# A fourth weight buffer in the first pass, and weight conversions at earlier units

**Profile.** How to read it: one execution, slowest core, us unless ns; L and a number is a source line. 1 busy time by engine, 2 the same in 40 slices (tenths; PEclk the granted TensorE clock), 3 DMA queues, 4 the chain that set the end, 5 groups by cost and what they waited for, 6 DMA issues and landing times.

```text
span 1509.6 us, 26833 instructions; the slowest of 8 cores (1487.1 to 1509.6 us)
## 1 busy us (share of the span) xinstructions
PE 1261.1 (84%) x8286; PEld 632.7 (42%) x8436; DVE 961.9 (64%) x1918; ACT 734.1 (49%) x1322; POOL 233.8 (15%) x266
## 2 busy tenths in 40 slices
PE   3656684798799999887888998997999998976996
PEld 2333432344344444443344444443555444433442
DVE  1544545266746577758589577767687667776745
ACT  1454633473355445744555446743665336734530
POOL 1220102021000022140233121210000221210001
PEclk9889787899999999999999999999999999998999
DMA  9799199949468898355486545233334337342433
GB/s 159 148 224 236 63 153 203 196 92 244 147 168 199 219 233 229 126 182 175 157 269 224 184 166 147 109 144 135 112 120 143 136 116 231 113 140 99 166 141 112
DMA packets 67516, 247.53 MB, mean 164 GB/s; under 512 B 10242, under 2 KB 31874, under 8 KB 44882
## 3 DMA queue, kind: packets, MB, share of 16 engines
q1 hardware_dynamic: 54706, 201.92, 39.7%
q0 software_dynamic: 12672, 43.88, 19.2%
HBM read 237.34 MB, written 61.50 MB: 198 GB/s over the span
## 4 chain that ended last, share of the span: by engine, by line
PE 55%; DVE 15%; DMA 12%; issue 9%; ACT 6%; SPq 1%; POOL 1%; DVEq 1%; ACTq 0%; POOLq 0%
PE pb L640 29%; PE pb L647 13%; PE pb L966 7%; DMA sb_wbuf<-W 4%; DMA sb_wbuf<-Wb 4%; DMA Wb<-sb_wbuf 2%; DVE sb_stat L1242 2%; SPq L1694 1%; PE pb L657 1%; DMA sp_kb<-kx 1%; DVE sb_xe L1342 1%; DVE sp_x L1427 1%; DVE sp_x L1249 1%; DVE sp_rg L1425 1%; DVE sb_S L1380 1%
## 5 line engine op out<-in xcount | busy, mean ns | idle before, releaser
L640 PE MATMUL pb<-sp_ke,sb_wbuf 128*128 128x512 bf16 x1365 | 316.9, 382 | 5.9 <-ACT sp_ke L1184 1.8
L640 PEld LDWEIGHTS pb<-sp_ke,sb_wbuf 128*128 128x128 bf16 x1408 | 134.3, 98 | 154.1 <-issue 8.9
L647 PE MATMUL pb<-sb_wbuf,sb_xTb 128*128 128x512 bf16 (+1 forms) x554 | 130.0, 382 | 17.9 <-DMA sb_wbuf<-Wb 16.5
L647 PE MATMUL pb<-sb_wbuf,sp_xTb 128*128 128x512 bf16 (+1 forms) x549 | 129.4, 379 | 8.9 <-DVE sp_bufA L1437 7.0
L1342 DVE TENSOR_TENSOR sb_xe<-sb_xe,sb_masks 128x512 bf16<-128x512 bf16 x136 | 67.1, 510 | 91.2 <-ACT sb_xe L1110 89.1
L1204 ACT ACTIVATE sp_rg<-pb 128x512 f32<-128x512 f32 x88 | 52.6, 598 | 134.9 <-PE pb L640 128.2
L1079 ACT ACTIVATE sb_tg<-pb 128x512 f32<-128x512 f32 x108 | 64.2, 595 | 92.9 <-PE pb L647 82.5
L640 PE MATMUL pb<-sb_xTb,sb_wbuf 128*128 128x512 bf16 x404 | 100.8, 405 | 8.4 <-DMA sb_wbuf<-Wb 5.3
L647 PE MATMUL pb<-sb_wbuf,sp_kb 128*128 128x512 bf16 x337 | 86.0, 399 | 24.9 <-ACT sp_kb L1165 11.9
L966 PE MATMUL pb<-sb_wbuf,sb_xe 128*128 128x512 bf16 x439 | 100.3, 384 | 4.6 <-DMA sb_wbuf<-W 2.3
L640 PE MATMUL pb<-sp_xTb,sb_wbuf 128*128 128x512 bf16 x405 | 96.5, 390 | 3.7 <-DMA sb_wbuf<-Wb 1.4
(11 more groups left out here) (271 smaller groups left out, 2184.4 us busy)
## 6 DMA issues: line engine op xcount, KB each, us to landing
sb_wbuf<-Wb SPq DMA_DIRECT2D x116, 1024.0 KB, 5.8
sb_wbuf<-W POOLq DMA_DIRECT2D x29, 1024.0 KB, 12.1
Wb<-sb_wbuf SPq DMA_DIRECT2D x29, 1024.0 KB, 11.0
sb_xe<-xtok SPq DMA_DIRECT2D x34, 256.0 KB, 5.2
y<-sp_x SPq DMA_DIRECT2D x16, 512.0 KB, 2.9
Wb<-W POOLq DMA_DIRECT2D x5, 1024.0 KB, 17.1
sp_bufA<-s SPq DMA_DIRECT2D x10, 512.0 KB, 4.5
hs<-sp_bufA SPq DMA_DIRECT2D x10, 512.0 KB, 4.8
```

Of the source, the lines that this page charges most:

```text
L640: ins = pe.matmul(pb[b][:, 0:n], lhsT=w[:, k, c4 * 128:(c4 + 1) * 128], rhs=rhs(k), start=(k == 0), stop=(k == 7))
L647: ins = pe.matmul(pb[b][0:m, a:512], lhsT=lhs(k), rhs=w[:, k, a:512], start=(k == 0), stop=(k == 7))
```

**Timings so far.**

- median of three runs: 1509.19 us (1506.43 to 1510.49)
- profiled execution: 1510.63 us, span 1509.6 us (core 0, the slowest)
- spans of the cores: 1487.1 to 1509.6 us
- mean granted TensorE clock: 0.941 to 0.954
- TensorE busy: 1261.1 us (84% of the span)
- VectorE busy: 961.9 us (64%)
- ScalarE busy: 734.1 us (49%)
- GpSimd busy: 233.8 us (15%)
- DMA moved: 247.53 MB, mean 164 GB/s
- chain that ended last: TensorE 55%, VectorE 15%, DMA 12%, issue 9%, ScalarE 6%

**Computes.**

```python
def trunk_layer(x, attn_fn, hgrn_fn, conv_buf, lb, w_in_l, norm_g_l, w_out_l, ...):
    qa, ka, va, hq, hf, hi, hg, ga, gb = split_columns(x @ w_in_l)
    o_attn, attn_state = attn_fn(qa, ka, va)               # window 128, meta tokens, sinks
    q, k, v, log_f = hgrn_gates(hq, hf, hi, lb)            # f = lb + (1-lb) sigmoid(hf)
    o_hg, hg_state = hgrn_fn(q, k, v, log_f)               # gated linear recurrence
    o_hg = rms_norm(o_hg, norm_g_l).astype(x.dtype) * jax.nn.silu(hg)
    merged = jax.nn.sigmoid(ga) * o_attn + jax.nn.sigmoid(gb) * o_hg
    x = layer_norm(DEEPNORM_ALPHA * x + merged @ w_out_l, ln1_g_l, ln1_b_l)
    ffn_out, conv_state = conv_ffn(x, conv_buf, w_up_l, conv_w_l, conv_b_l, w_down_l)
    x = layer_norm(DEEPNORM_ALPHA * x + ffn_out, ln2_g_l, ln2_b_l)
```

**Patch.** Pass 0 gets a fourth weight buffer, in SBUF that its own layout left free, so units are loaded up to three ahead there (`SLOTS`, `PREV` and `NEXT` say which buffer a unit takes, which unit had it before, and at which unit the next load is issued). The first three unit loads of the kernel become four. In pass 0 the meta rows and value rows of the key-value unit come between the log steps instead of behind them. The five conversions are issued at the first five units of pass 1 instead of at its fourth to eighth. The masks are loaded at a later unit. Sample scores rotate over four PSUM banks instead of two. `rsd` of pass 0 takes its own buffer.

```diff
--- before.py
+++ after.py
@@ -131,8 +131,7 @@
             put_f(st, 0)
             put_f(st, 1)
             put(st, *ku)
-            weave(st, [[k] for k in kd], ln_steps(0))
-            put(st, *vu, *kv)
+            weave(st, [[kd[0]], [kd[1], *vu], *[[k] for k in kv]], ln_steps(0))
         else:
             dense = [[(st, k)] for k in kv] + f_unit(st, 2) + f_unit(st, 3)
             back = ln_steps(0)
@@ -333,14 +332,18 @@
 
 ORDER = step_order()
 UNITS = [(st, s[1]) for st, s in ORDER if s[0] == "unit"]
-SLOT = {su: i % NWB for i, su in enumerate(UNITS)}
+FIRST = sum(st == 0 for st, _ in UNITS)
+SLOTS = [i % (NWB + 1) if i < FIRST else (FIRST + 1 + i) % NWB for i in range(len(UNITS))]
+PREV = [max([p for p in range(i) if SLOTS[p] == n], default=None) for i, n in enumerate(SLOTS)]
+SLOT = dict(zip(UNITS, SLOTS))
+NEXT = {p + 1: i for i, p in enumerate(PREV) if p is not None}
 INDEX = {su: i for i, su in enumerate(UNITS)}
 GATES = [(st,) + s for st, s in ORDER if s[0] in ("hg", "gb", "ga")]
 GATE = {g: n for n, g in enumerate(GATES)}
 ITEMS = [(st,) + s[1:] for st, s in ORDER if s[0] == "sc"]
 ITEM = {it: n for n, it in enumerate(ITEMS)}
 CONVERTED = list(range(U_UP, U_UP + 10, 2))
-CONVERT = dict(zip([(1, ("unit", u)) for u in (U_F + 2, U_F + 3, U_Q, U_Q + 1, U_HI)], CONVERTED))
+CONVERT = dict(zip([(1, ("unit", u)) for u in (U_F, U_F + 1, U_KV, U_F + 2, U_F + 3)], CONVERTED))
 CAST = {(0, u) for u in range(U_HG)} | {(1, u) for u in range(U_HG, NU_W) if u not in CONVERTED}
 XT = [(st, s[1]) for st, s in ORDER if s[0] == "mrg"]
 XTN = {sj: n for n, sj in enumerate(XT)}
@@ -442,7 +445,7 @@
 
         pb = [es.enter_context(nc.psum_tensor(f"pb{i}", [128, 512], F32)) for i in range(8)]
         ptv = [pb[i][:, :].bitcast(BF16) for i in range(8)]
-        RING_D, RING_C, RING_M, RING_K, RING_N, RING_ALL = (0, 1, 2), (3, 4), (5, 6, 7), (3,), (4, 5, 6, 7), tuple(range(8))
+        RING_D, RING_C, RING_M, RING_K, RING_N, RING_S, RING_ALL = (0, 1, 2), (3, 4), (5, 6, 7), (3,), (4, 5, 6, 7), (3, 4, 5, 6), tuple(range(8))
 
         ident = sb("ident", [128, 128], BF16)
         ones_bf = sb("ones_bf", [128, 64], BF16)
@@ -556,7 +559,8 @@
             Q["qq"] = bufA[:, 2048:3584].rearrange("p (h m t) -> p h m t", h=8, t=192)
             Q["k_dT"] = bufA[:, 3584:5632].rearrange("p (k t) -> p k t", t=256)
             Q["keT"] = ss("kb", [128, 8, 640], BF16)
-            ss("gap0", [128, 6656], BF16)
+            wbuf.append(ss("wbuf3", [128, 8, 512], BF16))
+            ss("gap0", [128, 2560], BF16)
             xmT = ss("xmT", [128, 8, 32], BF16)
             ss("gap1", [128, 512], BF16)
             Q["ke"] = ss("ke", [128, 5, 8, 128], BF16)
@@ -751,19 +755,19 @@
                 kc = kTc[k]
                 for h2 in range(2):
                     hs = slice(h2 * 64, (h2 + 1) * 64)
-                    b = fill(RING_C, ("ss", k, "new", h2), G["eS"], k, "new", h2)
+                    b = fill(RING_S, ("ss", k, "new", h2), G["eS"], k, "new", h2)
                     pe.matmul(pb[b][:, :], lhsT=kTn[hs, k, :], rhs=q[hs, 4 * k:4 * k + 4, 128:256], start=True, stop=True
...
@@ -1282,6 +1286,8 @@
                     dve.wait_ge(*G["eb"].at(st, h))
                     if h == 0 and st > 0:
                         dve.wait_ge(*G["S32"].at(st - 1, 3, 7))
+                    if h == 0 and st == 1:
+                        dve.wait_ge(*G["wst3"].at(U_HI))
                     if h == 0 and st == SSTATE + 1:
                         for q in range(12, 16):
                             dve.wait_ge(*G[f"hs{S_BUF[q]}"].at(q))
@@ -1424,7 +1430,7 @@
                         dve.wait_ge(*G["mrg"].at(*XT[XTN[st, j] - 1]))
                     dve.tensor_tensor(out=o1, in0=om, in1=late("TA", st, j), op=ALU.mult)
                     dve.wait_ge(*G["rsd"].at(st, j))
-                    dve.scalar_tensor_tensor(out=x1, in0=x1, scalar=rsd[j][:], in1=late("G", st, j), op0=ALU.mult, op1=ALU.mult).then_inc(*G["mrg2"].up(st, j))
+                    dve.scalar_tensor_tensor(out=x1, in0=x1, scalar=rsd[j if st else 4][:], in1=late("G", st, j), op0=ALU.mult, op1=ALU.mult).then_inc(*G["mrg2"].up(st, j))
                     dve.wait_ge(*G["mrg2"].at(st, j))
                     if XTN[st, j] > 1:
                         dve.wait_ge(*G["tr_m"].at(*XT[XTN[st, j] - 2]))
@@ -1530,8 +1536,8 @@
             def load(i):
                 st, u = UNITS[i]
                 n = SLOT[st, u]
-                if i >= NWB:
-                    before = UNITS[i - NWB]
+                if PREV[i] is not None:
+                    before = UNITS[PREV[i]]
                     sig, key = W_DONE.get(before, (G["v"], ()))
                     pool.wait_ge(*sig.at(*key))
                     if before in CAST:
@@ -1558,9 +1564,10 @@
                 q0, q1 = qcols(st)
                 if kind == "unit":
                     i = INDEX[st, s[1]]
-                    if i + NWB - 1 < len(UNITS) and UNITS[i + NWB - 1] in CAST and i > 0:
-                        load(i + NWB - 1)
+                    if i in NEXT and UNITS[NEXT[i]] in CAST:
+                        load(NEXT[i])
                     if st == 0 and s[1] == U_Q + 1:
+                        pool.dma_start(out=masks[:], in_=masks_d.rearrange("i p q -> p i q")).then_inc(*G["c_masks"].dma())
                         load_x(1)
                     if st == 0 and s[1] == U_HI:
                         load_cache(0)
@@ -1603,9 +1610,9 @@
                     m = s[1]
                     n = XTN[st, m]
                     pool.wait_ge(*G["ssq"].at(st, m))
-                    pool.tensor_scalar(out=rsd[m][:], in0=ssq[n % 2][:, 0:1], scalar1=4.0 / 1024.0, scalar2=16.0 * RMS_EPS, op0=ALU.mult, op1=ALU.add).then_inc(*G["rsd0"].up(st, m))
+                    pool.tensor_scalar(out=rsd[m if st else 4][:], in0=ssq[n % 2][:, 0:1], scalar1=4.0 / 1024.0, scalar2=16.0 * RMS_EPS, op0=ALU.mult, op1=ALU.add).then_inc(*G["rsd0"].up(st, m))
                     pool.wait_ge(*G["rsd0"].at(st, m))
-                    pool.tensor_tensor(out=rsd[m][:], in0=rsd[m][:], in1=nhalf[:], op=ALU.pow).then_inc(*G["rsd"].up(st, m))
+                    pool.tensor_tensor(out=rsd[m if st else 4][:], in0=rsd[m if st else 4][:], in1=nhalf[:], op=ALU.pow).then_inc(*G["rsd"].up(st, m))
                 elif kind == "sbp":
                     q = s[1]
                     if q == 0:
@@ -1628,8 +1635,8 @@
             pool.affine_select(out=ident[:], in_=ident[:], pattern=[[-1, 128]], compare_op=ALU.is_equal, fill=0.0, base=0,
                                channel_multiplier=1).then_inc(*G["ident"].up())
             load(2)
+            load(3)
             pool.dma_start(out=xmT[:], in_=xmT_d[:, :, :]).then_inc(*G["c_xmT"].dma())
-            pool.dma_start(out=masks[:], in_=masks_d.rearrange("i p q -> p i q")).then_inc(*G["c_masks"].dma())
             pool.wait_ge(*G["c_sp"].at("rowmask"))
             pool.wait_ge(*G["init"].at("nhalf"))
             for st, s in ORDER:
@@ -1692,8 +1699,8 @@
                         n = SLOT[st, u]
                         sp.wait_ge(*G[f"w{n}"].at(st, u))
                         sp.dma_start(out=Wb_d[u], in_=wbuf[n][:].rearrange("p k c -> p (k c)")).then_inc(*G[f"wst{n}"].dma(u))
-                    if i + NWB - 1 < len(UNITS) and UNITS[i + NWB - 1] not in CAST and (st, u) != (NST - 1, U_O + 1) and (st < 2 or u != U_KV):
-                        load(i + NWB - 1)
+                    if i in NEXT and UNITS[NEXT[i]] not in CAST and (st, u) != (NST - 1, U_O + 1) and (st < 2 or u != U_KV):
+                        load(NEXT[i])
                     if st == 1 and u == U_Q:
                         sp.wait_ge(*G["oaT"].at(1))
                         sp.wait_ge(*G["tr_s"].at())
@@ -1774,9 +1781,9 @@
                 elif kind == "wo" and s[2] == 0:
                     load_tokens(st, s[1], 1)
                     if s[1] == 3 and 0 < st < NST - 1:
-                        load(INDEX[st + 1, U_KV] + NWB - 1)
+                        load(NEXT[INDEX[st + 1, U_KV]])
                 elif kind == "wo" and (st, s[1]) == (NST - 1, 3):
-                    load(INDEX[st, U_O + 1] + NWB - 1)
+                    load(NEXT[INDEX[st, U_O + 1]])
                 elif kind == "u" and st == 0 and s[1] == NFF - 1:
                     sp.wait_ge(*G["halo_out"].at(0, NFF - 1))
                     sp.dma_start(out=convs_d[:, :, :, :], in_=cso).then_inc(*G["o_convs"].dma())
```

More of the change, by code:

```diff
@@ L614, in pe_program @@
             pe = nc.tensor
-            turn = {RING_D: 0, RING_C: 0, RING_M: 0, RING_K: 0, RING_N: 0, RING_ALL: 0}
+            turn = {RING_D: 0, RING_C: 0, RING_M: 0, RING_K: 0, RING_N: 0, RING_S: 0, RING_ALL: 0}
             release = [None] * 8
@@ L758, in sample_scores @@
                     hs = slice(h2 * 64, (h2 + 1) * 64)
-                    b = fill(RING_C, ("ss", k, "win", h2), G["eS"], k, "win", h2)
+                    b = fill(RING_S, ("ss", k, "win", h2), G["eS"], k, "win", h2)
```

(2 more changed lines are left out.)

**Outcome.** New time over old: 1.0052, so slower.

The kernel after takes 1519.42 us (median of 7 runs) against 1510.49 us of the kernel before (median of 7 runs, the three that gave 1509.19 us among them). The ratio is 1.0052, with a 95% interval of 1.0033 to 1.007: slower by about 8 us, where 23 us less (1486 us, range 1472 to 1502) had been forecast. In some executions the cores of one die show a lower clock and take longer; the ratios here leave those out, while a plain median counts them, so the ratios are what to compare.

What follows compares the result with a forecast made beforehand. The prediction took weight traffic to bound the kernel until about 300 us. Its terms of 12 us (first pass), 9 us (conversions) and 2 us (score banks) took 23 us off 1509.2, giving 1486 us, range 1472 to 1502.

Steps and rivals of the forecast that it cites:

- the 12 us for the first pass: Pass 0: a fourth weight buffer and value rows ahead of the log steps shorten the path by 12 us.
- the traffic of the first 300 us holds the kernel: Until about 300 us weight traffic, not arithmetic, holds the kernel; mean DMA share 0.86 on the slowest core.
- at most some 40 us in its holes: First 300 us: at a DMA share of 1.0 transfers take 258 us, so filling holes gives some 40 us at most.
- the five earlier weight conversions give 9 us net: Conversions move from the saturated stretch towards the half-empty one; 9 of 21.8 us of waits credited, for crowding first prompt units.
- four score banks give 2 us: Sample scores: four banks cut two waits through ScalarE, 10.6 us together, but its exponentials remain; 2 us.
- The way to a slower end that I named: Early conversions slow five loads, ScalarE blocks on the meta store: two 15 us stalls against 20 won, 1519 us; slower 0.05.
- After 300 us nothing was expected to change: Rest of the kernel after 300 us: no change on the path.

**Why the prediction was wrong.**

The forecast was 23 us less, 1486 us; measured were about 8 us more by the ratio, 1519 us by the median. The main cause of the slower time is the order of small loads in GpSimd's DMA queue. The change put the 32 columns of the meta tokens behind a fourth 1 MB weight load, and moved the masks from the start of the kernel to about 98 us, shortly before their use. With both put back and everything else of the change kept, the ratio to the kernel before was 0.9873 (0.9851 to 0.9894); the kernel after stood at 1.0052 (1.0033 to 1.007). That order cost about 27 us (1.0052 less 0.9873, of 1510 us), more than all that the rest of the change gave, about 19 us. Two steps of the forecast failed: the 12 us for the first pass, and the masks, which it put at nothing without a reason.

- **That the traffic of the first 300 us holds the kernel, with at most some 40 us in its holes.** This stood, as far as it went: the best kernel measured here got 19 us of them. But the DMA share of the first 300 us was 0.86 before and after. The share says how much could be gained, and not that queueing more gains it. Nor is 1.0 its upper end, as the limit of 40 us took it to be: in the kernel before it read 1.08 between 120 and 140 us.
- **That the fourth slot and the earlier value rows give 12 us in the first pass.** This is the step that failed. The first pass gained nothing: SyncE's first save of pass 0's rows, near the end of that pass's own weights, starts at 107.7 us before and 108.2 us after (mean of the 8 cores). On the slowest core alone, where the 12 us were read, it went from 111.1 to 109.1 us. I counted the load that was added at the front and not what it was put ahead of. The meta tokens landed 44.9 us after issue instead of 36.3, TensorE waited 12.2 us for them instead of 0.2, the log steps came later, and with them the casts that stand ahead of GpSimd's next weight load in its program, which went out at 77.1 us, after none since 48.3 us; the DMA share at 60 to 80 us fell from 0.64 to 0.44. With the meta tokens alone ahead of the fourth load again the ratio was 0.9962 (0.9931 to 0.9992) and the save started at 98.5 us, 9.2 us earlier than in the kernel before; with the meta tokens and the masks both in the old order it started at 100.2 us, 7.5 us earlier. So the slot and the value rows give some 8 us there once nothing small stands behind the fourth load. How much of it is due to either is open, as they were not run apart.
- **The masks had no term in the sum at all.** This step failed too. Issued at 97.9 us instead of 6.5 they landed 27.0 us later, behind and beside other traffic, and TensorE stood 7.3 us before the first masked scores. With the masks alone at the start again the ratio was 0.9984 (0.9965 to 1.0004), and the save of the first pass did not move (107.7 us): they cost their time behind it.
- **That the five earlier weight conversions give 9 us net.** Right in mechanism and size: moved alone in the kernel before they gave 0.9944 (0.9926 to 0.9962), or 8.5 us. They do delay the samples' attention (its rows were saved 20 us later, and one weight was waited for 23.9 us) and then give more back, as the reloads issued between 200 and 300 us landed in 7.2 to 12.1 us instead of 18.3 to 40.4. The gain did not show beside the rest of the change: with the conversions alone put back in the kernel after the ratio was 1.0044 (1.0026 to 1.0061), against 1.0052 with them early. So the gain could not be added to the rest; which of the other pieces took it up was not shown.
- **That four score banks give 2 us.** Not borne out: the waits on exponentials, 10.6 us in all and 7.8 us the longest, became one of 11.4 us on the reciprocal of the denominators, for which two of the four banks are used as well. Whether this costs time is open: with two banks put back alone the ratio was 1.0021 (1.0008 to 1.0033), but the samples' rows were saved no earlier (222.4 us against 221.6) and the mean span of the cores was no shorter (1509.1 us against 1508.0).
- **The way to a slower end that I named,** two stalls of 15 us from the early conversions and from the store of the meta rows, met the measured time (1519 us) by coincidence. A stall was there, a reload that took 35.2 us to land and 18.6 us of waiting, but with the conversions put back alone another reload took 41.3 us, the waits of this kind came to 25.2 us, and the kernel was no faster.
- **After 300 us nothing was expected to change.** From the start of the transfer that brings the saved gate rows back, at about 330 us (mean of the cores: 329.1 us before, 333.7 us after), to the end the means differ by 2.7 us of the 7.3 us between mean spans. Other kernels with the same order behind that mark differ from the kernel before by 1 to 5 us there (1500.7 - 329.1 = 1171.6 before, 1174.3 after, 1176.9 with the meta tokens and masks in the old order), so this part isn't explained; the larger part, 4.6 us, was there at the mark.

The Trainium skill, in "DMA: Bandwidth & Descriptors", section "Two DMAs through the same engine are not ordered", states that within one queue of one DMA engine descriptors start in order. The trace agrees: the meta tokens' load has 64 KB, and it took 8.6 us longer from issue to landing with one more weight load of 1 MB put ahead of it in the same queue. By that rule the delay, though not what it would cost, could have been seen from the diff alone.

**What to carry to other kernels.**

When a load is put into a queue, ask what now stands behind it: a small transfer that gates a chain of other engines belongs ahead of the large ones, however early it seems to be. A small table that is needed late was cheaper here at the start, where its 37 to 41 us to landing passed under the wait for the first weights, than just ahead of its use in a full stretch. And a program that both issues loads and computes delays its loads with whatever delays its computing: here one weight load went out at 77.1 us instead of 69.0.

**What was not expected of the hardware.**

The costs of the two misplaced loads added up: put back one at a time, the meta tokens and the masks gave 9.0 and 12.1 us by the time at which the saved gate rows are brought back, near 330 us, and 20.5 us together, although the DMA share of the first 300 us (0.86 to 0.88) hardly told these kernels apart. And an early transfer that slows a later weight can still shorten the whole: with the conversions moved alone in the kernel before, one reload took 31.3 us to land instead of 15.9, and the samples' rows were saved 20 us later, yet the gate rows were brought back 4.8 us earlier and the kernel took 8.5 us less.
